# Moving small ScalarE and VectorE pieces to other steps of a 256-step attention stream

### Which function is being tuned?

```python
# differential attention, 4 heads, two 64-wide maps each
p = softmax(q @ k.T / 8)                   # per head and map, 2048 x 2048
oa = rmsnorm((p[0] - lam * p[1]) @ v)      # 128 wide; q and k are RMS-normed and roped
# retention, 4 heads, both directions, in chunks of 128
intra = (q @ k.T * decay_mask) @ v
cross = (q * xi) @ state                   # state = state * decay + (k * zeta).T @ v
y = rmsnorm(intra + cross) * silu(gate)
merged = sigmoid(ga) * (oa @ w_a) + sigmoid(gr) * (y @ w_r)
out = merged @ w_out
```

### Which lines change?

Pieces of the three fill functions go to other steps; no piece is added, dropped or resized. In passes 0 to 16 the transposes of `qk1` go from step 1 to 2, the `v1` tile from 3 to 6 and its copy into the next pass, the square from 5 to 6, the two small activations of the norm from 7 to 0 of the next pass, and the norm behind the epilogue's combination. In all passes the epilogue's activations go from step 2 to 3 and its output from 3 to 4. In passes 24 to 31 the row sum goes behind the combination (step 1), its activations from step 1 to 3, and both gates from steps 2 and 3 to 5, behind the mask.

```diff
--- before.py
+++ after.py
@@ -1320,22 +1320,20 @@
     def pe_fill(pe, J):
         P, kp = divmod(J, 8)
         p = P - 16
+        if kp == 2 and 1 <= P <= 16:
+            pe_qk_transpose(pe, 1, P - 1)
         if P < 16:
             if kp == 0:
                 pe_tile(pe, 'rv', P, 6, 512)
-            if kp == 1 and P:
-                pe_qk_transpose(pe, 1, P - 1)
-            if kp == 3:
-                pe_tile(pe, 'v1', P, 7, 256)
             if kp == 4:
                 pe_tile(pe, 'qk1', P, 6, 512)
             if kp == 5 and P:
                 pe_epi_transpose(pe, P - 1)
+            if kp == 6:
+                pe_tile(pe, 'v1', P, 7, 256)
         elif P < 24:
             if kp == 0:
                 pe_tile(pe, 'rqk', rqk_pair(p)[0], 6, 512)
-            if kp == 1 and P == 16:
-                pe_qk_transpose(pe, 1, NT - 1)
             if kp == 1 and P > 16:
                 pe_kv(pe, p - 1, kv_bank(p - 1))
             if kp == 2:
@@ -1361,15 +1359,15 @@
     def act_fill(act, J):
         P, kp = divmod(J, 8)
         p = P - 16
-        if kp == 2 and P:
+        if kp == 0 and 1 <= P <= 16:
+            act_qk_rs(act, 1, P - 1)
+        if kp == 3 and P:
             act_epi(act, P - 1)
         if P < 16:
-            if kp == 5:
+            if kp == 6:
                 act_qk_square(act, 1, P)
-            if kp == 7:
-                act_qk_rs(act, 1, P)
         elif P >= 24:
-            if kp == 1 and p > 8:
+            if kp == 3 and p > 8:
                 act_y_rs(act, p - 1)
             if kp == 6 and p < 16:
                 act_y_copy(act, p)
@@ -1380,28 +1378,29 @@
         if kp == 0 and P:
             dve_epi_copy(dve, P - 1)
             if 1 <= P <= 16:
-                dve_qk_norm(dve, 1, P - 1)
+                v_copy(dve, 1, P - 1)
             if P >= 25:
                 epi_copy(dve, P - 2)
                 if p > 9:
                     y_copy(dve, p - 2)
-                dve_y_sum(dve, p - 1)
             dve_epi_scales(dve, P - 1)
         if kp == 1 and P:
             dve_epi_combine(dve, P - 1)
-        if kp == 3 and P:
-            dve_epi_out(dve, P - 1)
+            if 1 <= P <= 16:
+                dve_qk_norm(dve, 1, P - 1)
+            if P >= 25:
+                dve_y_sum(dve, p - 1)
+        if kp == 3 and 1 <= P <= 16:
+            qk_copy(dve, 1, P - 1)
         if P < 16:
             if kp == 1:
                 dve_rv(dve, P)
-            if kp == 2 and P:
-                qk_copy(dve, 1, P - 1)
-            if kp == 4:
-                v_copy(dve, 1, P)
+            if kp == 4 and P:
+                dve_epi_out(dve, P - 1)
             if kp == 6:
-                dve_qk_rope(dve, 1, P)
                 if P:
                     epi_copy(dve, P - 1)
+                dve_qk_rope(dve, 1, P)
         elif P < 24:
             if kp == 1:
                 dve_rqk_rope(dve, p, 0)
@@ -1409,12 +1408,12 @@
 
                 dve.wait_ge(PVM.sem, PVM.at(127))
                 dve.memset(RST, 0.0).then_inc(DCD.sem, DCD.up('state'))
-                qk_copy(dve, 1, NT - 1)
             if kp == 2 and P > 16:
                 dve_state(dve, p - 1, kv_bank(p - 1))
             if kp == 3:
                 dve_rqk_rope(dve, p, 1)
             if kp == 4:
+                dve_epi_out(dve, P - 1)
                 dve_rqk_copy(dve, p, 0)
             if kp == 6:
                 epi_copy(dve, P - 1)
@@ -1422,11 +1421,12 @@
         else:
             if kp == 2 and p < 16:
                 dve_state(dve, p - 1, kv_bank(p - 1))
-            if kp == 4 and p < 16:
-                dve_mask(dve, p)
-            if kp == 2 and p > 8:
+            if kp == 4:
+                if p < 16:
+                    dve_mask(dve, p)
+                dve_epi_out(dve, P - 1)
+            if kp == 5 and p > 8:
                 dve_y_gate(dve, p - 1, 0)
-            if kp == 3 and p > 8:
                 dve_y_gate(dve, p - 1, 1)
 
     def pool_fill(pool, J):
```

### Where does the old version spend its time?

One profiled execution on the slowest core, in us unless ns is written; L12 is line 12 of the kernel. 1 busy time (PEld: TensorE's weight loads), 2 busy tenths in 40 slices (PEclk: granted clock), 3 DMA queues, 4 the chain that ended last, 5 costly groups with the idle time before them and its releaser, 6 DMA issues.

```text
span 1850.3 us, 28838 instructions; the slowest of 8 cores (1839.7 to 1850.3 us)
## 1 busy us (share of the span) xinstructions
PE 1640.3 (89%) x10072; PEld 817.1 (44%) x10072; DVE 785.6 (42%) x1510; ACT 639.1 (35%) x977; POOL 269.6 (15%) x362
## 2 busy tenths in 40 slices
PE   0499999999997768899998777699999999999999
PEld 0244444444443334555555454244444444444444
DVE  2544433444365553555566556244552222221211
ACT  1422211222235445666666655122522221121100
POOL 0000101001011430101245332020200010100100
PEclk9999999999999798999999879899999999999999
DMA  9867859767382102000101003644435462834623
GB/s 259 214 133 150 170 133 205 177 138 158 81 148 46 23 1 35 2 2 2 24 2 23 15 2 82 175 81 69 70 64 96 85 109 51 160 71 78 109 66 89
DMA packets 59243, 166.34 MB, mean 90 GB/s; under 512 B 6368, under 2 KB 10592, under 8 KB 58592
## 3 DMA queue, kind: packets, MB, share of 16 engines
q0 software_dynamic: 34416, 92.32, 30.5%
q1 hardware_dynamic: 22512, 67.98, 11.8%
q10 hardware_dynamic: 2176, 4.19, 0.9%
HBM read 240.00 MB, written 16.78 MB: 139 GB/s over the span
## 4 chain that ended last, share of the span: by engine, by line
PE 73%; DVE 7%; issue 6%; DMA 6%; ACT 5%; POOL 2%; ACTq 1%; DVEq 0%; POOLq 0%; SPq 0%
PE pp L534 16%; PE pp L538 16%; PE pp L562 15%; PE pp L840 6%; PE pp L1522 5%; PE pp L1085 4%; PE pp L1056 3%; PE pp L1564 3%; ACT arena L1066 2%; DMA arena<-xT 2%; DMA arena<-w_br 1%; POOL arena L917 1%; PE pp L1536 1%; PE pp L1542 1%; DVE arena L465 1%
## 5 line engine op out<-in xcount | busy, mean ns | idle before, releaser
L534 PE MATMUL pp<-arena 128*128 128x512 bf16 x1408 | 336.4, 380 | 8.6 <-ACT arena L475 6.7
L538 PE MATMUL pp<-arena 128*128 128x512 bf16 x1408 | 333.6, 380 | 0.0
L562 PE MATMUL pp<-arena 128*128 128x512 bf16 x1408 | 307.2, 380 | 2.6 <-DVE arena L645 2.6
L633 DVE TENSOR_TENSOR arena<-arena,pp 128x512 bf16<-128x512 f32 x176 | 120.8, 687 | 416.0 <-PE pp L538 403.6
L589 ACT ACTIVATE arena<-pp 128x512 f32<-128x512 f32 x176 | 104.9, 597 | 465.1 <-PE pp L534 465.0
L1066 ACT ACTIVATE arena<-pp 128x1024 bf16<-128x1024 f32 x256 | 247.7, 1024 | 29.8 <-PE pp L1056 28.1
L840 PE MATMUL pp<-arena 128*128 128x512 bf16 (+1 forms) x896 | 191.1, 362 | 34.8 <-DVE arena L898 21.4
L534 PEld LDWEIGHTS pp<-arena 128*128 128x128 bf16 x1408 | 137.7, 98 | 177.9 <-issue 15.0
L562 PEld LDWEIGHTS pp<-arena 128*128 128x128 bf16 x1408 | 138.1, 98 | 171.7 <-issue 8.8
L538 PEld LDWEIGHTS pp<-arena 128*128 128x128 bf16 x1408 | 138.0, 98 | 166.7 <-issue 1.6
L1085 PE MATMUL pp<-arena 128*128 128x129 bf16 x2048 | 165.5, 226 | 5.0 <-DVE arena L1092 5.0
(11 more groups left out here) (139 smaller groups left out, 1350.0 us busy)
## 6 DMA issues: line engine op xcount, KB each, us to landing
arena<-w_ada SPq DMA_DIRECT2D x72, 512.0 KB, 8.1
arena<-f1w POOLq DMA_DIRECT2D x44, 512.0 KB, 9.0
arena<-f2w POOLq DMA_DIRECT2D x44, 512.0 KB, 7.0
x_kept<-arena SPq DMA_DIRECT2D x32, 256.0 KB, 6.1
arena<-x_kept SPq DMA_DIRECT2D x4, 2048.0 KB, 19.9
outT<-arena SPq DMA_DIRECT2D x16, 512.0 KB, 4.3
arena<-f1w POOLq DMA_DIRECT2D x16, 384.0 KB, 11.8
arena<-f2w POOLq DMA_DIRECT2D x16, 384.0 KB, 11.6
```

The source lines that it names most:

```text
L534: mm = pe.matmul(ps(2 * q), lhsT=W1s[n][j % 3][:, k, fl * 128:(fl + 1) * 128], rhs=HTG[n][half][:, k, :], start=(k == 0), stop=(k == NCH - 1))
L538: mm = pe.matmul(ps(2 * q + 1), lhsT=W3s[n][j % 3][:, k, fl * 128:(fl + 1) * 128], rhs=HTG[n][half][:, k, :], start=(k == 0), stop=(k == N ...
L562: mm = pe.matmul(ps(4 + half), lhsT=W2s[n][j % 2][:, f, dl * 128:(dl + 1) * 128], rhs=GT[n][:, f, half * 512:(half + 1) * 512], start=(f = ...
L633: dve.tensor_tensor(out=GT[n][:, f, half * 512:(half + 1) * 512], in0=SL[n][q], in1=ps(2 * q + 1), op=ALU.mult).then_inc(GLU.sem, GLU.up(( ...
```

### What were the times without the change?

| | |
|---|---|
| time, median of 3 | 1852.25 us |
| profiled execution, time | 1851.87 us |
| its span, slowest core | 1850.3 us |
| PE / DVE / ACT / POOL busy | 1640.3 / 785.6 / 639.1 / 269.6 us |
| exponential of the stream, L1066 | 256 x 1024 ns, 247.7 us |
| chain that ended last, by engine | PE 73%, DVE 7%, issue 6%, DMA 6%, ACT 5%, POOL 2% |

### What did the forecast say?

The prediction took TensorE to set the pace of the stream. Savings of 11 us in the first part, 0 in the second and 10 in the last took 1852 minus 21 to 1831 us, range 1817 to 1843.

### Did it help?

The kernel now needs 1.4% less time.

The kernel takes 1825.93 us (median of 4 runs) against 1851.92 us before, a ratio of 0.9856 with a 95% interval of 0.9834 to 0.9878. The profiled execution's span is 1825.5 us on its slowest core. The ratios here compare only executions in which no die ran slow, each kernel with executions of the kernel before taken beside it, so they can differ a little from the quotient of two times.

What follows compares the result with a forecast made beforehand.

Steps and rivals of the forecast that it cites:

- First part: Passes 0 to 15, 12.9 us each before: net 0.7 us a pass saved over 15 passes, 11 us.
- two waits of 0.50 and 0.48 us a pass: TensorE's waits before the next step's scores in passes 0 to 15; both go as ScalarE's square and norm activations move.
- new wait: In step 3, which has lost its tile, the epilogue's activations land and add 0.2 to 0.3 us a pass.
- second wait: TensorE's 0.48 us in passes 0 to 15; norm activations beside the 1.9 us projection of step 0 help remove both waits.
- Second part: Passes 16 to 23, 12.1 us each, bound by TensorE at 96% busy; only the epilogue moves, so 0.
- Last part: Passes 24 to 31, 16.7 us each before: net 1.4 us saved in each of 7 passes, 10 us.
- new wait at retention's scores: Step 3, late passes: scores need the bank VectorE's state update frees, no earlier than before; over 1 us comes back.
- later exponential behind the copy of y: Late passes: the later gates delay the copy of y and so this exponential; no size of its own given.
- move of the gates: Late passes: gates behind mask and output delay the copy of y and the exponential behind it; no separate size.
- wait of 0.99 us: TensorE's second idle time in late passes, after 1.83 us, laid to ScalarE's 3.14 us row-sum wait; most of 2.8 goes.
- TensorE's clock: At 0.86 in passes 24 to 31; a higher clock there would add some saving, given no size.
- The risk that was named: VectorE's norm holds step 2's transposes, gates hold the copy of y; half a microsecond lost a pass, 1864 us; no chance given.

### Why was the prediction right in its time and wrong in one of its reasons?

It forecast 1831 us, 21 us less, in a range of 1817 to 1843, and within 2% as the likeliest case; 1825.93 us were measured, 26 us less. Attention is a stream of 256 steps, eight to a pass. In each step ScalarE makes one exponential, and TensorE, which sets the pace, needs it for its next work.

**The main cause.** ScalarE works through its list in order, and pieces stood in it that had to wait for another engine, directly ahead of an exponential whose inputs were ready and which TensorE needed next. In passes 1 to 15 it was the square of the Q/K projection: it stood 2.6 us a pass for the projection's end, and TensorE then stood 0.50 us. With the change undone for the square alone, the kernel takes 1834.36 us and not 1825.93, and these passes 190.9 us and not 182.4. In passes 25 to 31 it was the epilogue's two activations. They stood right behind the activations of retention's norm, which wait for retention's row sum on VectorE, with a single exponential between them. Moved one step later alone, with the output they feed, they bring the kernel before from 1851.92 to 1841.13 us, and passes 24 to 31 from 129.7 to 119.4 us.

The Trainium skill, page "PSUM — Partial Sum Buffer", section "Engine vs sequencer instructions", says that the queues of ScalarE, VectorE and GpSimd are strictly first in, first out. By that rule a piece that waits delays everything behind it, and the traces agree: the exponential of step 6 ran only behind the square, 0.55 us too late for TensorE in the kernel with the square put back.

**First part, forecast 11 us, measured 14.9 (197.3 to 182.4 us).** The forecast took away two waits of 0.50 and 0.48 us a pass and put 0.2 to 0.3 us of new wait into step 3, for the epilogue's activations there. The two waits went as told. The term that was mis-sized is the new wait: over all 15 passes the waits view shows 0.4 us for the exponential and 2.0 us of transposes waiting for the norm, 0.16 us a pass together, against 16.3 us of waits before, 1.09 a pass. The reason given for the second wait was half of it: the forecast had it go because the norm's activations come beside the projection of step 0. With them put back as well as the square the passes took hardly longer than with the square alone (191.1 and 190.9 us), as by the timeline the tile that projects V (v1), now in step 6, covers them in step 7. Nor is that tile needed: with it back in step 3, and ScalarE's pieces as changed, the kernel took 1825.12 us. So either of two moves was enough for this wait. That both undone would bring it back is not shown by a run of its own, only by the kernel before.

**Second part, forecast 0, measured +1.6 us.** Passes 17 to 23 take 0.12 us more each (84.4 to 85.2 us) wherever the epilogue is one step later. There, on core 0, TensorE's transposes wait 2.7 us in all for GpSimd's part of the rope (L1001) and not 1.9. Pass 16 takes 0.8 us more: TensorE stands 0.40 us for VectorE's moved norm, and 0.71 us in step 2 before retention's second projection, for VectorE to free bank 6, as VectorE comes to that work later, behind the norm. Both are small, and neither was in the sum.

**Last part, forecast 10 us, measured 11.0 (129.7 to 118.7 us), and here a reason failed.** The forecast counted passes 25 to 31; these gave 9.0 us (112.3 to 103.3), 1.3 a pass where 1.4 was forecast, and pass 24 gave the rest. It laid the gain to the row sum: ScalarE stood 3.14 us for it, TensorE then 1.83 and 0.99 us, and most of both was to go with the move of the sum's activations, less over 1 us of new wait at retention's scores and a later exponential behind the copy of y. All of this happened. Over these passes of core 0, TensorE's waits for the exponential fell from 23.9 to 7.1 us, and 14.6 us of waits before retention's scores came in, 2.1 a pass, whose bank VectorE's state update frees 5.6 us behind the accumulator copy (1054.03 to 1059.64) with or without the change. But the gain does not need the row sum's move. With the row sum and its activations put back the kernel took 1827.26 us, 1.3 more; with the epilogue's activations and output alone moved, passes 25 to 31 took 102.6 us, no longer than with the whole change. The forecast also counted the move of the gates, VectorE's products of retention's output with its gate, as a small loss; alone it left the stream at 440.4 us. The step that failed is the cause given to the wait of 0.99 us: the forecast had it go with the row sum's wait, and it had one of its own, the epilogue's activations between two exponentials. With these one step later it is gone while the 1.83 us still stand.

The start of the exponential of step 3 behind the accumulator copy (median of passes 26 to 30 on 8 cores) says how the two moves meet: 5.20 us before, 4.17 with the epilogue's move alone and also with the row sum put back, 1.94 with the whole change. From 5.20 to 4.17 the passes get shorter; from 4.17 to 1.94 they don't, as the state update holds TensorE in step 3. Whether the row sum's move alone, with the epilogue's activations left in step 2, would have been enough too is open, as no run has it. An estimate from the rows after the change says that it may: the combination then ends 3.44 us behind the copy and the epilogue's activations take 0.58 us, so the exponential of step 3 could start at about 4.0 us. Nor was the output's move on VectorE, which lets the mask start earlier, tried without the activations'; the gates' move alone also brought the mask forward, by 0.9 us, and gave nothing.

TensorE's clock, which the forecast named and gave no time, is part of the saving. Before, in a typical pass, the scores behind the 0.99 us wait took 0.61 us and not 0.39, and for 5.94 us from there the granted clock was 0.50, 1.2 GHz and not 2.4 (mean of the pass 0.80, TensorE busy 12.43 us of 16.74). With the epilogue alone moved, passes ran at 0.88 to 1.00 with 11.29 to 9.97 us busy. The Trainium skill, page "TensorE: Matmul & The Clock Gate", part 1, says that the gate follows how busy the array has been, and gives half and full rate as its two states; the rows show just these two durations. Over passes 25 to 31 (medians of 8 cores) TensorE was busy 80.7 us before and 74.3 after, and idle 31.6 and 29.3, so more of the 9.0 us shows as faster matmuls than as shorter waits. How the gain divides between wait and clock as causes is open all the same: with the row sum put back TensorE was busy 79.4 us there, almost as long as before, and idle only 25.2, and the passes took 104.6 us. In these kernels the lower clock mostly ran in time that TensorE would have waited.

**Pass 0** gave 1.0 us (16.8 to 15.8, median of the cores), which was not in the sum. In the kernel before, the square cost TensorE 0.6 us there on every core (with the square put back pass 0 takes 16.3 us), and the v1 tile of step 3 waited on five cores, up to 2.7 us, for the transfer of w_v. With the change no core waits for either.

**The risk that was named.** The forecast's way to a slower kernel had two parts. VectorE's norm behind the combination does hold the transposes of step 2, but for 0.13 us a pass (2.0 us in 15). The copy of y did wait for the gates, up to 2.0 us; yet passes 25 to 31 take only 0.7 us more in all with the whole change (103.3 us) than with the gates and the row sum left where they were (102.6).

### What carries over to other kernels?

When an engine that feeds the pace-setter works through one list, look for pieces in it that wait for a producer and stand ahead of an item whose inputs are ready; move the piece behind that item, even if it needs no less waiting itself. Of several waits in a row, try each move alone on the kernel before and take each alone out of the kernel after, before laying the gain to the longest. Here the move aimed at ScalarE's wait of 3.14 us could be taken out at a cost of 1.3 us, since another engine's chain held the next step at the same place, while the move of two activations that waited 0.40 us themselves gave 10.2 us alone. Taking a move out doesn't by itself say that it is worthless: where either of two moves would do, each can be taken out alone at almost no cost. Taking out the v1 tile's move cost nothing, and that of the norm's activations 0.2 us beyond the square's.

### What did the runs show that was not expected?

- The same 150 TensorE instructions of a late pass were busy 9.97 us at a granted clock of 1.00 and 11.29 us at 0.89, and the pass took 14.70 and 14.85 us: 1.3 us of busy time for 0.15 us of time.
- The gates' move alone gave a ratio of 0.9986 (0.9976 to 0.9997) with the stream at 440.4 us in both; the 2 us lie outside it, where the first exponential starts anywhere from 687.4 to 698.4 us by core and run, with the same instructions ahead of it in every kernel. A difference of that size at the end says nothing on the stream; the distance between two marks within it does.
